# Low-rank projection as f32 matmuls of 64 columns over the raw blocks of x, three blocks of x in halves

## Chip, cores and metric

The kernel runs on all 8 cores of one Trainium2 chip. Each core computes 128 of the 1024 rows of the output, from its own inputs; the cores exchange nothing. The metric is the device time in microseconds (us) of the slowest core, as a median over runs.

## What is computed

One block of a streaming encoder with two gated branches. The change concerns the first branch's forget gate: a projection of the normalised input to 16 numbers per row (`a_lr`), and from these the gate of 512 channels.

```python
hn = rmsnorm(h, norm_mix[l])                 # x * rsqrt(mean(x^2) + eps) * norm_mix
proj = hn @ w_in[l]
(gq, gk, gv, gg, ga, sq, sk, sv, gate_a, gate_b) = jnp.split(proj, split_at, axis=-1)   # ga: 16 columns
...
log_alpha = jax.nn.log_sigmoid((a_lr @ w_alpha2) + b_alpha) / GLA_TAU     # a_lr = ga, w_alpha2: 16 x 512
cum = jnp.cumsum(log_alpha.reshape(kshape), axis=2)
k_to_end = kf * jnp.exp(total[:, :, None] - cum)
```

Everything after that (chunked linear attention, a sliding-window attention, two gates, an output projection, a squared-ReLU MLP) is untouched.

## The kernel before

It is written out engine by engine, with semaphores. A core holds the transposed x of its 128 rows and of the 896 rows ahead of them as eight blocks of 128 features by 1024 rows, f32, 512 KB each (`raw_piece(x_at(k))`, tile `w_raw`). Products that need nearly full precision are made of `float32r` matmuls: a number is split into a high part (`..._hi`, rounded by ACT) and the rest (`..._lo`, by DVE), and `three` (L1031 to L1033) issues hi*hi, hi*lo and lo*hi. All weights come as pieces of 512 KB through the same kind of buffer, are split by `high` on ACT (L510) and `low` on DVE (L748), and are used by PE in the order of a list, `STEPS`.

The stage that the change touches is the first 43 us. The DMA queue of SP fetches x blocks and first weight pieces into the six buffers of `w_raw`; the seventh and later loads wait until the block that a buffer held is no longer read. For each block k, ACT writes `xg_hi` = round(x * norm_mix) (L532/L534; the first two blocks, `HALVED = 2`, in two halves of 512 rows, so that work can begin sooner) and x squared (L516); DVE writes `xg_lo` = x * norm_mix - xg_hi (L785/L789) and adds the squares up (L769). PE then issues, for each block, `low_rank(k)` and, up to block 4, that block's part of the first K projection (`first_block` or `k_block`, six matmuls over 512 rows each); blocks 5 to 7 of the low rank come in one run, and then their K parts. Behind that stand the second K projection ("K1", 48 matmuls) with `squares` (L1070, two plain f32 matmuls) in it, two tiny ones (L1077, L1078), and the `STEPS`.

`low_rank(k)` (L1061) is four f32r matmuls: the stationary operand `wa_both` has 128 columns (4 copies of the high and the low part of the 16 columns of the weight), the moving one is `xg_hi`, then `xg_lo`, in two halves of 512 rows. It waits for the conversions. The result, 128 partitions by 1024 rows in banks 0 and 1, is multiplied by the row scale (L806), split again into `a_low` (partitions 0 to 63 rounded, 64 to 127 the rest, L562 and L811), and is the moving operand of the four Z steps, two f32r matmuls over 128 partitions each (L1134), against `w_a2`, whose partitions hold the high and the low part of `w_alpha2` in turn.

The same program has plain f32 matmuls elsewhere, each of which the profile shows as two records: `squares`, and in the steps SC, KE, KV (L1269: 64 partitions of input, 256 moving columns), OG and PV (L1310: 64 stationary columns, 512 moving columns, outputs alternately on partitions 0 to 63 and 64 to 127). The scores (step S) are f32r with 64 partitions of input, for `r = 0` partitions 0 to 63 and for `r = 1` partitions 64 to 127, `three` matmuls for the one and then `three` for the other.

Of the kernel before, what the change touches and what calls it, by code (L numbers as in the profile page):

```python
# [52 lines left out]
GATE_B = GATE_A + D_MODEL  # L53


C_MIX, C_MLP, C_BA, C_GN, C_QN, C_KN, C_SINK, C_ALL = 0, 8, 16, 20, 22, 23, 24, 40

N_ID, N_DIST, N_CAUSAL, N_ALL = 0, 128, 384, 512

# [74 lines left out]


X_BEFORE = 1
HALVED = 2


def x_at(k):  # L140

    return k if k < X_BEFORE else k + 1
# [71 lines left out]
def program(nc, xt, xh, x_own, consts, wt, wga, wa2, params, out):  # L214
    with ExitStack() as ctx:
# [85 lines left out]

        with ExitStack() as region:
            sb("hold_ac1", [P, a_floats + c_floats], F32, region)
            wa_both = sb("wa_both", [P, KB, WA_ROWS, 2, RANK], F32R, region)
            wa_raw = sb("wa_raw", [P, KB, RANK], F32, region)
            x_sqs = sb("x_sqs", [P, KB, SEQ], F32, region)
            wa2_raw = sb("wa2_raw", [P, GLA_HEADS * DK], F32, region)
# [33 lines left out]
        w0_in, w0_hi, w0_lo, x_hi_half, x_lo_half = (sem("w0_in"), sem("w0_hi"), sem("w0_lo"), sem("x_hi_half"),  # L341
                                                     sem("x_lo_half"))
        const_set = sem("const_set")
        wa_hi, wa_lo, wa2_hi, wa2_lo = sem("wa_hi"), sem("wa_lo"), sem("wa2_hi"), sem("wa2_lo")
        raw_in = [sem(f"raw_in{i}") for i in range(len(HOMES))]
        hi_done, lo_done = sem("hi_done"), sem("lo_done")
        piece_done, own_done = sem("piece_done"), sem("own_done")
# [1 line left out]

        x_hi, x_sq = sem("x_hi"), sem("x_sq")  # L350
        x_lo, x_add = sem("x_lo"), sem("x_add")
        alow_pe, rs_pe, rs_ln, rs_exp = sem("alow_pe"), sem("rs_pe"), sem("rs_ln"), sem("rs_exp")
        alow_mul, alow_hi = sem("alow_mul"), sem("alow_hi")
        alow_done, rscol_pe, rscol_done, xo_done = sem("alow_done"), sem("rscol_pe"), sem("rscol_done"), sem("xo_done")
        k_out = sem("k_out")
# [84 lines left out]
        @block.sync  # L440
        def _(sp):
            stream = {x_at(k): ("x", k) for k in range(KB)}
            stream.update({w_at(m): ("w", m) for m in range(PIECES)})
            weights_at = 0
            history = {FIRST[s]: s[1] for s in STEPS if s[0] == "G"}
            for n in range(KB + PIECES):
                if n == 1:
                    sp.dma_start(wa_raw[:], wga).then_inc(wga_in, 16)
                    sp.dma_start(raw_piece(n)[:, 0:HALF], wt[0][:, 0:HALF]).then_inc(w0_in, 16)
                    weights_at = 1  # L450
                    continue
                if n == 3:
                    sp.dma_start(raw_piece(1)[:, HALF:], wt[0][:, HALF:]).then_inc(raw_in[raw_slot(1)], 16)
                kind, i = stream[n]
                if kind == "x":
                    src = xt[i]
                elif i in history:
                    src = xh[history[i]]
                else:
                    src = wt[weights_at]  # L460
                    weights_at += 1
                before = raw_before(n)
                home = HOMES[raw_slot(n)][0]
                if before is None and home == "gates":
                    sp.wait_ge(piece_done, end_of(("K", 3)))
                elif before is None and home in ("tail", "probT0", "act_o0"):
                    sp.wait_ge(piece_done, end_of(("G", 7)))
                elif before is None and home == "gt":
                    sp.wait_ge(piece_done, end_of(("V", 1, 2, 4)))
                elif before is None and home == "state":  # L470
                    sp.wait_ge(og_pe, 2)
                elif before is None and home == "prob":
                    sp.wait_ge(pt_pe, 2 * KV_HEADS)
                elif before is None and home == "probT":
                    sp.wait_ge(pv_pe, 2)
                elif before is None and home == "act_o":
                    sp.wait_ge(piece_done, end_of(("BG", 1, 2, 4)))
                elif before is None:
                    pass
                elif stream[before][0] == "x":  # L480
                    wait_square(sp, stream[before][1])
                    sp.wait_ge(x_lo, stream[before][1] + 1)
                else:
                    wait_lo(sp, stream[before][1])
                size = PIECE if kind == "x" else piece_size(i)
                sp.dma_start(raw_piece(n, size), src).then_inc(raw_in[raw_slot(n)], 16)

            sp.wait_ge(out_done, len(OUT_PARTS))
            sp.dma_start(out[:, OUT_PARTS[-1]], out_tok[:, OUT_PARTS[-1]]).then_inc(stored, 16)
            sp.wait_ge(stored, len(OUT_PARTS) * 16)  # L490
# [11 lines left out]
        def _(act):  # L502
# [42 lines left out]
            a.activation(xo[0][:], xg[0][:, :, 0:P].bitcast(F32), ACT.Copy).then_inc(xo_done, 1)  # L545
            high(2)
            act.wait_ge(wa2_in, 16)
            a.activation(w_a2[:], wa2_raw[:], ACT.Copy).then_inc(wa2_hi, 1)
            high(3)
            act.wait_ge(x_lo, KB)  # L550
            a.activation(xo[1][:], xg[1][:, :, 0:P].bitcast(F32), ACT.Copy).then_inc(xo_done, 1)
# [7 lines left out]
            for g in range(2):  # L559
                c = slice(g * HALF, (g + 1) * HALF)  # L560
                act.wait_ge(alow_mul, g + 1)
                a.activation(a_low[:, c], t_e[:, 1, c], ACT.Copy).then_inc(alow_hi, 1)  # L562

            def softplus(h):

# [176 lines left out]
        def _(dve):  # L742
# [8 lines left out]
            def k_evict(h):  # L751
# [3 lines left out]
                v.tensor_tensor(k_raw(h)[:], pair(k_banks(h)), rs_x[:], ALU.mult).then_inc(k_out, 1)  # L755

            dve.wait_ge(wga_in, 16)
            wa_rep = wa_raw[:].unsqueeze(2).to_broadcast([P, KB, WA_ROWS, RANK])
            v.tensor_copy(wa_both[:, :, :, 0], wa_rep).then_inc(wa_hi, 1)
            dve.wait_ge(wa_hi, 1)  # L760
            v.tensor_tensor(wa_both[:, :, :, 1], wa_rep, wa_both[:, :, :, 0].bitcast(F32),
                            ALU.subtract).then_inc(wa_lo, 1)

            def add(k):

# [28 lines left out]
            for j in range(3, KB):  # L794
                add(j)
            dve.wait_ge(wa2_hi, 1)
            for r in (slice(32, 64), slice(96, 128)):
                v.tensor_tensor(w_a2[r, :], wa2_raw[r, :], w_a2[r, :].bitcast(F32), ALU.subtract).then_inc(wa2_lo, 1)
            low(2)
            low(3)  # L800

            dve.wait_ge(alow_pe, 1)
            dve.wait_ge(rs_exp, 1)
            for g in range(2):
                c = slice(g * HALF, (g + 1) * HALF)
                v.tensor_tensor(t_e[:, 1, c], ps[:, g, :], t_a[:, c], ALU.mult).then_inc(alow_mul, 1)  # L806
            r = slice(64, 128)
            for g in range(2):
                c = slice(g * HALF, (g + 1) * HALF)
                dve.wait_ge(alow_hi, g + 1)  # L810
# [215 lines left out]
        def _(pe):  # L1026
# [26 lines left out]

            def low_rank(k):

                cut = wa_both[:, k].rearrange("p w s r -> p (w s r)")
                for part, (done, half) in enumerate(((x_hi, x_hi_half), (x_lo, x_lo_half))):
                    for g in range(2):
                        c = slice(g * HALF, (g + 1) * HALF)
                        pe.wait_ge(half if k < HALVED and g == 0 else done, k + 1)  # L1060
                        ins = t_.matmul(ps[:, g, :], cut, xg[part][:, k, c], start=k == 0 and part == 0,  # L1061
                                        stop=k == KB - 1 and part == 1)
                if k == KB - 1:
                    ins.then_inc(alow_pe, 1)

            def squares():

# [12 lines left out]
            pe.wait_ge(const_set, 2)  # L1080
            for _ in range(WARM):
                t_.matmul(ps[:, 7, 0:P], ones[:], ones[:], start=True, stop=True)
            pe.wait_ge(wa_lo, 1)
            def k_block(h, g, k):
                c = slice(g * HALF, (g + 1) * HALF)
                return three(ps[:, k_banks(h) + g, :], weights(FIRST[("K", h)], k, P), (xg[0][:, k, c], xg[1][:, k, c]),
# [2 lines left out]
            def first_block(k):  # L1089

                w = weights(0, k, P)
                o = [ps[:, k_banks(0) + g, :] for g in range(2)]
                x = [[xg[part][:, k, g * HALF:(g + 1) * HALF] for g in range(2)] for part in range(2)]
                pe.wait_ge(w0_hi, 1)
                for g in range(2):
                    t_.matmul(o[g], w[0], x[0][g], start=k == 0, stop=False)
                for g in range(2):
                    t_.matmul(o[g], w[0], x[1][g], start=False, stop=False)
                pe.wait_ge(w0_lo, 1)
                for g in range(2):  # L1100
                    t_.matmul(o[g], w[1], x[0][g], start=False, stop=False)

            for k in range(KB):
                low_rank(k)
                if k < HALVED:
                    first_block(k)
                elif k < K_WITH_LOW:
                    wait_lo(pe, 0)
                    for g in range(2):
                        k_block(0, g, k)  # L1110
            for k in range(K_WITH_LOW, KB):
                for g in range(2):
                    ins = k_block(0, g, k)
            ins.then_inc(piece_done, 1)
# [8 lines left out]
            for step in STEPS:  # L1123
                name, i = step[0:2]
                m0 = FIRST[step]
                if name == "Z":
                    if i == 0:
                        rs_columns()
                        pe.wait_ge(alow_done, 2)
                        pe.wait_ge(wa2_lo, 2)  # L1130
                    else:
                        pe.wait_ge(z_min, i)
                    for g in range(2):
                        ins = t_.matmul(ps[:, 4 + g, :], w_a2[:, i * DK:(i + 1) * DK], a_low[:, g * HALF:(g + 1) * HALF],  # L1134
                                        start=True, stop=True)
                    ins.then_inc(z_pe, 1)
                elif name in ("EX", "QN"):
# [300 lines left out]
```

## Time and profile before

| what | us |
| --- | --- |
| median of 3 runs | 349.53 (348.73 to 391.8) |
| the profiled execution's own time | 349.02 |
| its span on the slowest core (core 7) | 347.2 (other cores 345.5 to 347.0) |
| PE busy in the span | 339.0 (98%) |
| DVE, ACT busy | 278.7 (80%), 247.1 (71%) |
| granted TensorE clock | 0.999 to 1.000 on every core |
| DMA, mean | 240 GB/s, 83.21 MB |

The span runs from the first instruction to the last on that core; about 1.8 us of the execution lie around it. PE is TensorE's matmuls, PEld its weight loads, DVE VectorE, ACT ScalarE, SP the engine whose queue issues the loads. A matmul's recorded length contains the time in which it drains, so consecutive records overlap; what a matmul costs in a stream is the distance from its start to the next one's. L12 is line 12 of the kernel before.

### The profile page before, as it was taken

To read this page: it belongs to the slowest core of one execution; us is meant where nothing else is said; L and a number is where in the kernel's file an instruction comes from. 1 tells how busy PE (TensorE), PEld (TensorE's weight loads), DVE (VectorE), ACT (ScalarE), POOL (GpSimd) and SP (SyncE) were. 2 spreads that over 40 slices of the span, in tenths; PEclk is the share of its full clock that TensorE was granted. 3 is DMA by queue.
4 is the path that set the end of the run, shared out by engine and by line. 5 is a ranking of instruction groups with operands and counts; after the bars stand their busy time and mean duration, and the time that the engine had idled before them with its cause. 6 is when DMAs were issued, how large, how long until landed. Compare 5 with 4: busy or idle time off the path is not lost.

```text
span 347.2 us, 4412 instructions; the slowest of 8 cores (345.5 to 347.2 us)
## 1 busy us (share of the span) xinstructions
PE 339.0 (98%) x1612; PEld 271.2 (78%) x1612; DVE 278.7 (80%) x336; ACT 247.1 (71%) x335; POOL 1.0 (0%) x7
## 2 busy tenths in 40 slices
PE   7899999999999999999999999999999999999996
PEld 6567788888788888888887578687878888888884
DVE  2599699877986575557589975989999989998893
ACT  4796769757974464533959688877889888888870
POOL 0000000000000000000000000000000000000000
PEclk9999999999999999999999999999999999999999
DMA  8999443350998745659629999999999999999601
GB/s 183 296 268 279 134 121 125 121 171 4 265 328 249 258 178 164 185 185 297 203 86 270 338 318 337 329 334 340 319 328 327 318 338 325 328 330 333 215 2 60
DMA packets 23781, 83.21 MB, mean 240 GB/s; under 512 B 2768, under 2 KB 3152, under 8 KB 23760
## 3 DMA queue, kind: packets, MB, share of 16 engines
q1 hardware_dynamic: 22896, 81.47, 73.8%
q10 hardware_dynamic: 864, 1.46, 1.4%
q8 instruction: 13, 0.21, 0.2%
q14 instruction: 8, 0.07, 0.1%
HBM read 82.40 MB, written 0.52 MB: 239 GB/s over the span
## 4 chain that ended last, share of the span: by engine, by line
PE 85%; DVE 8%; DMA 3%; ACT 1%; SPq 1%; issue 1%; DVEq 0%
PE ps L1031 26%; PE ps L1033 25%; PE ps L1032 25%; DVE w_lo L748 5%; DMA w_raw<-xt 3%; PE ps L1310 1%; PE ps L1300 1%; PE ps L1333 1%; PE ps L1177 1%; ACT xg_hi L534 1%; PE ps L1281 1%; PE ps L1278 1%; PE ps L1134 1%; PE ps L1061 1%; PE ps L1269 1%
## 5 line engine op out<-in xcount | busy, mean ns | idle before, releaser
L748 DVE TENSOR_TENSOR w_lo<-w_raw,w_hi 128x1024 fp32r<-128x1024 f32 (+1 forms) x63 | 73.7, 1208 | 7.0 <-ACT w_hi L510 7.0
L510 ACT ACTIVATE w_hi<-w_raw 128x1024 fp32r<-128x1024 f32 (+1 forms) x63 | 64.8, 1045 | 16.9 <-PE ps L1033 16.8
L748 DVE TENSOR_TENSOR w_lo<-w_more,w_hi 128x1024 fp32r<-128x1024 f32 x41 | 48.6, 1221 | 0.1
L510 ACT ACTIVATE w_hi<-w_more 128x1024 fp32r<-128x1024 f32 x41 | 43.3, 1063 | 7.6 <-PE ps L1033 7.5
L748 DVE TENSOR_TENSOR w_lo<-w_gt,w_hi 128x1024 fp32r<-128x1024 f32 x32 | 37.9, 1221 | 2.9 <-ACT w_hi L510 2.9
L1031 PE MATMUL ps<-w_hi,xo_hi 128*128 128x512 f32 x96 | 38.8, 404 | 0.0
L510 ACT ACTIVATE w_hi<-w_gt 128x1024 fp32r<-128x1024 f32 x32 | 33.6, 1063 | 5.9 <-PE ps L1033 5.7
L1032 PE MATMUL ps<-w_lo,xo_hi 128*128 128x512 f32 x96 | 37.6, 392 | 0.0
L1033 PE MATMUL ps<-w_hi,xo_lo 128*128 128x512 f32 x96 | 37.6, 391 | 0.0
L1031 PE MATMUL ps<-w_hi,act_h_hi 128*128 128x512 f32 x64 | 26.0, 405 | 0.4 <-DVE act_h_lo L1001 0.4
L1031 PE MATMUL ps<-w_hi,act_u_hi 128*128 128x512 f32 x64 | 25.3, 395 | 0.0
L1033 PE MATMUL ps<-w_hi,act_h_lo 128*128 128x512 f32 x64 | 25.1, 392 | 0.0
L1033 PE MATMUL ps<-w_hi,act_u_lo 128*128 128x512 f32 x64 | 25.1, 392 | 0.0
L1032 PE MATMUL ps<-w_lo,act_h_hi 128*128 128x512 f32 x64 | 25.0, 390 | 0.0
L1032 PE MATMUL ps<-w_lo,act_u_hi 128*128 128x512 f32 x64 | 24.9, 389 | 0.0
L1031 PE MATMUL ps<-xg_hi,w_hi 128*128 128x512 f32 x60 | 24.2, 403 | 0.0
L1032 PE MATMUL ps<-xg_lo,w_hi 128*128 128x512 f32 x60 | 23.7, 395 | 0.0
L1033 PE MATMUL ps<-xg_hi,w_lo 128*128 128x512 f32 x60 | 23.7, 395 | 0.0
L1031 PE MATMUL ps<-kend,w_hi 128*128 128x512 f32 x56 | 22.3, 399 | 0.0
L673 ACT ACTIVATE gt_hi<-ps,cols 128x512 fp32r<-128x512 f32 x8 | 5.5, 691 | 23.3 <-PE ps L1033 23.3
L1032 PE MATMUL ps<-kend,w_hi 128*128 128x512 f32 x56 | 22.1, 394 | 0.0
L1033 PE MATMUL ps<-kend,w_lo 128*128 128x512 f32 x56 | 22.1, 394 | 0.0
(224 smaller groups left out, 688.9 us busy)
## 6 DMA issues: line engine op xcount, KB each, us to landing
w_raw<-wt SPq DMA_DIRECT2D x57, 512.0 KB, 7.2
w_more<-wt SPq DMA_DIRECT2D x41, 512.0 KB, 17.2
w_gt<-wt SPq DMA_DIRECT2D x32, 512.0 KB, 14.8
w_gates<-wt SPq DMA_DIRECT2D x9, 512.0 KB, 4.7
w_raw<-xt SPq DMA_DIRECT2D x8, 512.0 KB, 8.3
w_raw<-xh SPq DMA_DIRECT2D x6, 448.0 KB, 6.7
w_gates<-xh SPq DMA_DIRECT2D x2, 448.0 KB, 8.3
w_raw<-wt SPq DMA_DIRECT2D x2, 256.0 KB, 6.4
```

The lines of the kernel that those rows point to most:

```text
L510: a.activation(w_hi[:, m % SLOTS, 0:size], raw_piece(n, size), ACT.Copy).then_inc(hi_done, 1)
L534: a.activation(xg[0][:, k, c], raw_piece(x_at(k))[:, c], ACT.Copy, scale=cols[:, C_MIX + k:C_MIX + k + 1]).then_inc(x_hi, 1)
L673: a.activation(gt[0][:, i], ps[:, 2 + i % 2, :], ACT.Copy, scale=cols[:, C_MIX + i:C_MIX + i + 1]).then_inc(g_hi, 1)
L748: v.tensor_tensor(w_lo[:, s, 0:size], raw_piece(w_at(m), size), w_hi[:, s, 0:size].bitcast(F32), ALU.subtract).then_inc(lo_done, 1)
L1031: t_.matmul(o, x[0], w[0], start=start, stop=False)
L1032: t_.matmul(o, x[0], w[1], start=False, stop=False)
L1033: return t_.matmul(o, x[1], w[0], start=False, stop=stop)
L1061: ins = t_.matmul(ps[:, g, :], cut, xg[part][:, k, c], start=k == 0 and part == 0, stop=k == KB - 1 and part == 1)
L1134: ins = t_.matmul(ps[:, 4 + g, :], w_a2[:, i * DK:(i + 1) * DK], a_low[:, g * HALF:(g + 1) * HALF], start=True, stop=True)
L1177: ins = t_.transpose(blocks(6 + j // 4)[:, j % 4], t_e[:, i % 2, (j + 1) * P:(j + 2) * P], ident)
L1269: ins = t_.matmul(ps[:, 4 + h // 2, h % 2 * DV:(h % 2 + 1) * DV], ke_tok[:, h], v_tok[0:CHUNK, h], start=True, stop=True)
L1278: t_.matmul(o, masked[:, h], v_tok[:, h], start=True, stop=False, skip_group_check=True)
```

## The change

The low rank no longer uses the split of x. DVE makes one table, `wa_rows`: the 16 columns of the weight times `norm_mix`, in plain f32, four copies, so 64 columns. `low_rank(k)` is two plain f32 matmuls (two halves of 512 rows) of the raw block of x against 64 columns, into partitions 0 to 63. It waits for the block's load alone, and counts `low_done`, which SP now also waits for before it loads over a block. The K matmuls take over the waits for `xg_hi` and `xg_lo` that `low_rank` held. Behind it, `a_low` and `w_a2` have 64 partitions instead of 128; which copies of `w_a2` are the high part and which the rest comes from two columns of signs in `cols`, in two DVE operations instead of two. Three blocks of x are converted in halves instead of two.

```diff
-HALVED = 2
+HALVED = 3
+LOW_ROWS = 4 * RANK
...
-            wa_both = sb("wa_both", [P, KB, WA_ROWS, 2, RANK], F32R, region)
+            wa_rows = sb("wa_rows", [P, KB, WA_ROWS, RANK], F32, region)
...
                 elif stream[before][0] == "x":
+                    sp.wait_ge(low_done, stream[before][1] + 1)
                     wait_square(sp, stream[before][1])
                     sp.wait_ge(x_lo, stream[before][1] + 1)
...
-            a.activation(w_a2[:], wa2_raw[:], ACT.Copy).then_inc(wa2_hi, 1)
+            a.activation(w_a2[0:LOW_ROWS], wa2_raw[0:LOW_ROWS], ACT.Copy).then_inc(wa2_hi, 1)
...
-                a.activation(a_low[:, c], t_e[:, 1, c], ACT.Copy).then_inc(alow_hi, 1)
+                a.activation(a_low[0:LOW_ROWS, c], t_e[0:LOW_ROWS, 1, c], ACT.Copy).then_inc(alow_hi, 1)
...
             dve.wait_ge(wga_in, 16)
-            wa_rep = wa_raw[:].unsqueeze(2).to_broadcast([P, KB, WA_ROWS, RANK])
-            v.tensor_copy(wa_both[:, :, :, 0], wa_rep).then_inc(wa_hi, 1)
-            dve.wait_ge(wa_hi, 1)
-            v.tensor_tensor(wa_both[:, :, :, 1], wa_rep, wa_both[:, :, :, 0].bitcast(F32),
-                            ALU.subtract).then_inc(wa_lo, 1)
+            dve.wait_ge(cols_in, 16)
+            v.tensor_tensor(wa_rows[:], wa_raw[:].unsqueeze(2).to_broadcast([P, KB, WA_ROWS, RANK]),
+                            cols[:, C_MIX:C_MIX + KB].unsqueeze(2).unsqueeze(3).to_broadcast([P, KB, WA_ROWS, RANK]),
+                            ALU.mult).then_inc(wa_set, 1)
...
-            for r in (slice(32, 64), slice(96, 128)):
-                v.tensor_tensor(w_a2[r, :], wa2_raw[r, :], w_a2[r, :].bitcast(F32), ALU.subtract).then_inc(wa2_lo, 1)
+            r = slice(0, LOW_ROWS)
+            v.tensor_scalar(wa2_raw[r], wa2_raw[r], cols[r, C_SIGN + 1:C_SIGN + 2], None, ALU.mult).then_inc(wa2_part, 1)
+            dve.wait_ge(wa2_part, 1)
+            v.scalar_tensor_tensor(w_a2[r], w_a2[r].bitcast(F32), cols[r, C_SIGN:C_SIGN + 1], wa2_raw[r], ALU.mult,
+                                   ALU.add).then_inc(wa2_lo, 1)
...
-                cut = wa_both[:, k].rearrange("p w s r -> p (w s r)")
-                for part, (done, half) in enumerate(((x_hi, x_hi_half), (x_lo, x_lo_half))):
-                    for g in range(2):
-                        c = slice(g * HALF, (g + 1) * HALF)
-                        pe.wait_ge(half if k < HALVED and g == 0 else done, k + 1)
-                        ins = t_.matmul(ps[:, g, :], cut, xg[part][:, k, c], start=k == 0 and part == 0,
-                                        stop=k == KB - 1 and part == 1)
-                if k == KB - 1:
-                    ins.then_inc(alow_pe, 1)
+                wait_raw(pe, x_at(k))
+                for g in range(2):
+                    ins = t_.matmul(ps[0:LOW_ROWS, g, :], wa_rows[:, k].rearrange("p w r -> p (w r)"),
+                                    raw_piece(x_at(k))[:, g * HALF:(g + 1) * HALF], start=k == 0, stop=k == KB - 1)
+                ins.then_inc(low_done, 1)
...
-            pe.wait_ge(wa_lo, 1)
+            pe.wait_ge(wa_set, 1)
...
                 for g in range(2):
+                    pe.wait_ge((x_hi_half, x_hi)[g], k + 1)
                     t_.matmul(o[g], w[0], x[0][g], start=k == 0, stop=False)
                 for g in range(2):
+                    pe.wait_ge((x_lo_half, x_lo)[g], k + 1)
                     t_.matmul(o[g], w[0], x[1][g], start=False, stop=False)
...
                 elif k < K_WITH_LOW:
                     wait_lo(pe, 0)
+                    pe.wait_ge(x_lo, k + 1)
                     for g in range(2):
                         k_block(0, g, k)
             for k in range(K_WITH_LOW, KB):
+                pe.wait_ge(x_lo, k + 1)
                 for g in range(2):
                     ins = k_block(0, g, k)
...
-                        ins = t_.matmul(ps[:, 4 + g, :], w_a2[:, i * DK:(i + 1) * DK], a_low[:, g * HALF:(g + 1) * HALF],
+                        ins = t_.matmul(ps[:, 4 + g, :], w_a2[0:LOW_ROWS, i * DK:(i + 1) * DK],
+                                        a_low[0:LOW_ROWS, g * HALF:(g + 1) * HALF],
                                         start=True, stop=True)
```

What stands where on PE at the start of the program, with the semaphores waited for, before (block 0: low rank, then K; `wa_lo` is the table, `x_hi`, `x_lo` are the conversions):

```order
L1061 MATMUL ps<-xg_hi,wa_both 128x512 [waits x_hi_half,wa_lo]
L1061 MATMUL ps<-xg_hi,wa_both 128x512 [waits x_hi]
L1061 MATMUL ps<-xg_lo,wa_both 128x512 [waits x_lo_half]
L1061 MATMUL ps<-xg_lo,wa_both 128x512 [waits x_lo]
L1096 MATMUL ps<-xg_hi,w_hi 128x512 [waits w0_hi]
```

and the same place now (`raw_in0` is the load of block 0; output of the low rank 64 partitions):

```order
L1063 MATMUL ps<-w_raw,wa_rows 64x512 [waits raw_in0,wa_set]
L1063 MATMUL ps<-w_raw,wa_rows 64x512
L1098 MATMUL ps<-xg_hi,w_hi 128x512 [waits x_hi_half,w0_hi]
L1098 MATMUL ps<-xg_hi,w_hi 128x512 [waits x_hi]
L1101 MATMUL ps<-xg_lo,w_hi 128x512 [waits x_lo_half]
L1101 MATMUL ps<-xg_lo,w_hi 128x512 [waits x_lo]
```

The waits for the conversions have moved from the low rank to the K matmuls behind it, and the low rank has two instructions per block instead of four.

On DVE the program began with these rows (the table in two operations, then the low part of block 0 in halves, then that of the first weights):

```order
L759 CAST wa_both<-wa_raw 128x32x16
L761 TENSOR_TENSOR wa_both<-wa_raw,wa_both 128x32x16
L785 SCALAR_TENSOR_TENSOR xg_lo<-w_raw,cols,xg_hi 128x512
L789 SCALAR_TENSOR_TENSOR xg_lo<-w_raw,cols,xg_hi 128x512
L775 TENSOR_TENSOR w_lo<-w_raw,w_hi 128x512
```

and now begins with:

```order
L762 TENSOR_TENSOR wa_rows<-wa_raw,cols 128x512
L787 SCALAR_TENSOR_TENSOR xg_lo<-w_raw,cols,xg_hi 128x512
L791 SCALAR_TENSOR_TENSOR xg_lo<-w_raw,cols,xg_hi 128x512
L777 TENSOR_TENSOR w_lo<-w_raw,w_hi 128x512
L779 TENSOR_SCALAR neg_sink<-cols 128x16
```

One operation stands ahead of the low part of block 0 instead of two.

## Rows read from the trace of the kernel before

**Rows 1.** The page's part 4: chain that ended last, shares by engine

```profile
PE 85%; DVE 8%; DMA 3%; ACT 1%; SPq 1%; issue 1%; DVEq 0%
```

**Rows 2.** Waits of PE, whole span: total us, times, longest

```profile
PE ps L1061 <- DVE xg_lo L789: 1.2, 3, 0.6
...
PE ps L1317 <- DVE merged L986: 0.6, 1, 0.6
...
PE ps L1031 <- DVE act_h_lo L1001: 0.4, 1, 0.4
```

**Rows 3.** Timeline of PE, 7 to 43 us: start us, length us, instruction

```profile
7.33 0.73 PE L1061 MATMUL ps<-xg_hi,wa_both 128*128 128x512 f32 x2 [1.09 <-DVE wa_both L761]
...
25.81 0.40 PE L1031 MATMUL ps<-xg_hi,w_hi 128*128 128x512 f32 x1
...
33.98 0.39 PE L1033 MATMUL ps<-xg_hi,w_lo 128*128 128x512 f32 x1
...
42.69 0.40 PE L1033 MATMUL ps<-xg_hi,w_lo 128*128 128x512 f32 x1
```

**Rows 4.** Chain that ended last, in order of time: start us, length us, what

```profile
34.37 1.72 PE ps L1070 x4
```

**Rows 5.** Timeline of PE at the f32 matmuls of L1269

```profile
183.83 0.39 PE L1033 MATMUL ps<-w_hi,xo_lo 128*128 128x512 f32 x1
184.15 1.99 PE L1269 MATMUL ps<-v_tok,ke_tok 64*128 64x256 f32 x8
...
186.41 0.40 PE L1032 MATMUL ps<-w_lo,xo_hi 128*128 128x512 f32 x1
```

**Rows 6.** Timeline of PE at the f32 matmuls of 64 columns, L1310

```profile
216.98 0.40 PE L1033 MATMUL ps<-w_hi,act_s_lo 128*128 128x512 f32 x1
217.31 1.94 PE L1310 MATMUL ps<-probT,kv_tok 128*64 128x512 f32 x8
...
219.52 0.39 PE L1032 MATMUL ps<-w_lo,act_s_hi 128*128 128x512 f32 x1
```

**Rows 7.** Timeline of PE at the scores, 64 rows each

```profile
151.68 0.40 PE L1033 MATMUL ps<-kend,w_lo 128*128 128x512 f32 x1
152.00 0.39 PE L1031 MATMUL ps<-kT_hi,qT_hi 64*128 64x256 f32 x2
152.23 0.29 PE L1032 MATMUL ps<-kT_lo,qT_hi 64*128 64x256 f32 x2
...
153.26 0.40 PE L1032 MATMUL ps<-w_lo,xo_hi 128*128 128x512 f32 x1
```

**Rows 8.** Timeline of PE at a Z step (L1134)

```profile
49.60 0.62 PE L1134 MATMUL ps<-a_low,w_a 128*128 128x512 f32 x2
50.05 0.39 PE L1031 MATMUL ps<-w_hi,xo_hi 128*128 128x512 f32 x1
```

**Rows 9.** Timeline of ACT: arrivals of x and squares; idle before in brackets

```profile
9.08 0.72 ACT L532 ACTIVATE xg_hi<-w_raw,cols 128x512 fp32r<-128x512 f32 x1 [0.56 <-DMA w_raw<-xt]
...
12.49 1.15 ACT L534 ACTIVATE xg_hi<-w_raw,cols 128x1024 fp32r<-128x1024 f32 x1 [0.59 <-DMA w_raw<-xt]
15.21 1.15 ACT L534 ACTIVATE xg_hi<-w_raw,cols 128x1024 fp32r<-128x1024 f32 x1 [1.57 <-DMA w_raw<-xt]
...
21.20 2.18 ACT L534 ACTIVATE xg_hi<-w_raw,cols 128x1024 fp32r<-128x1024 f32 x2
...
24.23 2.95 ACT L516 ACTIVATE x_sqs<-w_raw 128x1024 f32<-128x1024 f32 x3
```

**Rows 10.** Timeline of DVE: the table's two ops, x_lo of blocks 0, 6, 7

```profile
6.12 0.43 DVE L759 CAST wa_both<-wa_raw 128x512 fp32r<-128x512 f32 x1 [6.12 <-DMA wa_raw<-wga]
6.58 0.69 DVE L761 TENSOR_TENSOR wa_both<-wa_raw,wa_both 128x512 fp32r<-128x512 f32 x1
...
7.85 0.74 DVE L789 SCALAR_TENSOR_TENSOR xg_lo<-w_raw,cols,xg_hi 128x512 fp32r<-128x512 f32 x1
...
22.71 2.48 DVE L789 SCALAR_TENSOR_TENSOR xg_lo<-w_raw,cols,xg_hi 128x1024 fp32r<-128x1024 f32 x2
```

More of the change, by code:

```diff
@@ L53 @@
 GATE_B = GATE_A + D_MODEL
-C_MIX, C_MLP, C_BA, C_GN, C_QN, C_KN, C_SINK, C_ALL = 0, 8, 16, 20, 22, 23, 24, 40
+C_MIX, C_MLP, C_BA, C_GN, C_QN, C_KN, C_SINK, C_SIGN, C_ALL = 0, 8, 16, 20, 22, 23, 24, 40, 42
 N_ID, N_DIST, N_CAUSAL, N_ALL = 0, 128, 384, 512
@@ L343, in program @@
         const_set = sem("const_set")
-        wa_hi, wa_lo, wa2_hi, wa2_lo = sem("wa_hi"), sem("wa_lo"), sem("wa2_hi"), sem("wa2_lo")
+        wa_set, low_done, wa2_hi, wa2_part, wa2_lo = (sem("wa_set"), sem("low_done"), sem("wa2_hi"), sem("wa2_part"),
+                                                      sem("wa2_lo"))
         raw_in = [sem(f"raw_in{i}") for i in range(len(HOMES))]
@@ L351, in program @@
         x_lo, x_add = sem("x_lo"), sem("x_add")
-        alow_pe, rs_pe, rs_ln, rs_exp = sem("alow_pe"), sem("rs_pe"), sem("rs_ln"), sem("rs_exp")
+        rs_pe, rs_ln, rs_exp = sem("rs_pe"), sem("rs_ln"), sem("rs_exp")
         alow_mul, alow_hi = sem("alow_mul"), sem("alow_hi")
@@ L796, in _ @@
             dve.wait_ge(wa2_hi, 1)
-            for r in (slice(32, 64), slice(96, 128)):
-                v.tensor_tensor(w_a2[r, :], wa2_raw[r, :], w_a2[r, :].bitcast(F32), ALU.subtract).then_inc(wa2_lo, 1)
+            r = slice(0, LOW_ROWS)
[3 more added lines that the diff above has]
+                                   ALU.add).then_inc(wa2_lo, 1)
             low(2)
             low(3)
-            dve.wait_ge(alow_pe, 1)
+            dve.wait_ge(low_done, KB)
             dve.wait_ge(rs_exp, 1)
@@ L805, in _ @@
                 c = slice(g * HALF, (g + 1) * HALF)
-                v.tensor_tensor(t_e[:, 1, c], ps[:, g, :], t_a[:, c], ALU.mult).then_inc(alow_mul, 1)
-            r = slice(64, 128)
+                v.tensor_tensor(t_e[r, 1, c], ps[r, g, :], t_a[r, c], ALU.mult).then_inc(alow_mul, 1)
+            r = slice(2 * RANK, LOW_ROWS)
             for g in range(2):
@@ L1129, in _ @@
                         pe.wait_ge(alow_done, 2)
-                        pe.wait_ge(wa2_lo, 2)
+                        pe.wait_ge(wa2_lo, 1)
                     else:
@@ L1406 @@
     twice = lambda v: np.tile(f(v)[0], 2)[:, None]
+    sign = np.where(np.arange(P) % (2 * RANK) < RANK, 1.0, -1.0)[:, None].astype(np.float32)
     params = np.ascontiguousarray(np.concatenate(
         [by_block(norm_mix, KB), by_block(norm_mlp, KB), by_block(b_alpha, GLA_HEADS), by_block(gla_norm, 2),
-         twice(swa_q_norm), twice(swa_k_norm), np.repeat(f(swa_sinks)[0][HEAD_OF][None], P, axis=0)], axis=1))
+         twice(swa_q_norm), twice(swa_k_norm), np.repeat(f(swa_sinks)[0][HEAD_OF][None], P, axis=0),
+         sign, (1 - sign) / 2], axis=1))
     q, s = np.arange(P)[:, None], np.arange(P)[None, :]
```

## Prediction

> **What bounds the kernel now.** I read the page's chain first: PE holds 85% of what ended last [rows 1]. The waits of PE come next. Behind the first 26 us they are two, 0.6 us for `merged` and 0.4 us for `act_h_lo`, and ahead of that the low rank waits for `xg_lo` [rows 2]. So from block 7 on PE works without a stop to the end, apart from 1.0 us, and what the first stage ends later the whole kernel ends later; the reader is to see that no later wait is there to swallow it. The 8% of DVE in the chain change that little: there DVE works hand in hand with PE, which waited those 1.0 us for it.
>
> The stage itself is read from PE's timeline [rows 3] and the chain in order of time [rows 4]. The 36 f32r matmuls from 25.81 to 33.98 us start 8.17/35 = 0.2334 us apart: that is the price of one over 512 columns. The stage runs from 7.33 us to the end of the second K projection, 42.69 + 0.23 = 42.92 us, so 35.6 us. In it are 96 K matmuls, 32 of the low rank and `squares`: 128 x 0.2334 + 1.72 = 31.6 us. The other 4.0 us are idle time, nearly all ahead of 26 us, while x arrives and is split. That is all that the change can win on PE.
>
> **The change, part by part.**
>
> *The price of an f32 matmul.* `squares` are two f32 matmuls of 128 columns over 512, four records in the profile, and take 1.72 us [rows 4]: 0.43 us a record, 0.86 us a matmul. With 64 columns there is one place, L1310: four matmuls, eight records, between 216.98 + 0.23 and 219.52 - 0.23 us, 2.08 us in all [rows 6]. Eight times 0.43 would be 3.44 us, so there two records ran side by side: 0.43 us a matmul. So the bounds are 0.43 and 0.86 us, and the question is which two ran together. The scores answer it [rows 7]: `three` issues L1031, L1032, L1033 on partitions 0 to 63 and then the same on 64 to 127, but the trace has L1031 twice, then L1032 twice: PE brought forward the matmul that uses the other half of the array. L1310 also goes to the two halves in turn (output partitions 0 to 63, then 64 to 127). The counterpart is L1269: four f32 matmuls, all on input partitions 0 to 63. Its eight records take from 184.06 to 186.18 us [rows 5], 2.12 us for 8 records of 256 columns, which at half of 0.43 us are 1.72 us one after another; side by side they would be 0.86 us. The new `low_rank` writes partitions 0 to 63 with both halves of a block, so it is like L1269. I take 0.86 us, 1.72 us per block where four f32r matmuls took 0.93 us. Over eight blocks: 13.76 - 7.47 = +6.3 us.
>
> *The change of shape.* What is left in these groups is a price for going in and out of half an array: L1310 2.08 - 4 x 0.43 = 0.36 us [rows 6], L1269 2.12 - 1.72 = 0.40 us [rows 5], the scores 153.26 - 0.23 - 151.91 = 1.12 us less six pairs of 0.117 us, 0.42 us [rows 7]. `squares`, full width among full width, pay nothing: from 33.98 to 42.69 us stand 30 matmuls and `squares`, 30 x 0.2334 + 1.72 = 8.72 us, which is the whole distance [rows 3, 4]. The low rank goes in and out six times (blocks 0 to 4, and 5 to 7 in one run): 6 x 0.36 = +2.2 us; below, nothing, if it hides in a wait.
> The Trainium skill, "TensorEngine Tiling (Array Packing)", Key Properties, says that changing the tiling mode drains TensorE; this trace agrees, at 0.36 to 0.42 us a round trip.
>
> *The Z steps.* They now use 64 partitions of `a_low` and `w_a2`, so they leave the full array too. Today two matmuls take 50.05 - 49.60 = 0.45 us and nothing beside [rows 8]. Three of the four stand among full-width matmuls: 3 x 0.39 = 1.2 us; the first follows the tiny matmuls of one partition (L1077, L1078) and has part of the price already, so 0.2 us. Sum +1.4 us; the bounds are 0 and 1.6.
>
> *What is won.* The low rank needs only a loaded block. To see whether PE still idles I lay the stage out anew. The table is one DVE operation instead of two. The first began at 6.12 us with its data's landing, the second at 6.58 and took 0.69 us [rows 10]; an operation like the second, begun at 6.12, makes the table ready near 6.85 us with the step to PE, where PE began at 7.33. Block 0 takes 0.36 + 1.72 us to 8.94 us, its six K matmuls (1.40 us) to 10.3; each further block is 3.5 us, so the low ranks of blocks 1 to 4 begin at 10.3, 13.8, 17.3, 20.8 us, that of blocks 5 to 7 at 24.2 us. Blocks 1, 2 and 3 arrive at 9.08, 12.49 and 15.21 us, and the last two are already being split from 21.20 us [rows 9]: always over a microsecond early. The K matmuls need `xg_lo`: that of block 0 ended at 8.6 us before and comes 0.46 us sooner, against 8.94; those of blocks 6 and 7 end at 25.2 us [rows 10], against 29.7 us when block 5's K begins. So PE has no idle time left: the 4.0 us are won, and 0.46 us at the start.
>
> *What costs nothing.* `HALVED = 3` gives block 2 to PE sooner, but its K part comes at 15.9 us and DVE is done by then: its cover is the low rank of the same block, and without it 0.4 us are at stake. The `w_a2` operations on DVE are two, as before. The scale chain from `squares` to `a_low` takes as long as before and starts as much later as K1 ends later, under the rest of K1. SP's new wait for `low_done`: for block 0 it ends near 8.7 us, when `xg_lo` ended before (8.6). For blocks 5 to 7 it ends at 26.3, 28.0 and 29.7 us instead of with their squares (24.23 to 27.2 us [rows 9]); behind it in SP's queue are three weight pieces, the first of them used behind the Z step that today stands at 49.60 us [rows 8]. Cover: well over 10 us; ACT splits in order, DVE behind it, and only if both missed that would PE wait.
>
> *Sum.* Stage: 96 x 0.2334 + 32 records x 0.43 + 1.72 + 2.2 = 40.1 us from 6.85, so its end moves from 42.92 to 46.9 us, +4.0. With the Z steps +5.4 us. Made against the execution's own 349.02 us (1.8 us of it outside the span) that is 354.4 us. The median of the runs shown, 349.53 us, is 0.5 us above that execution; on it the change is +1.4%.
>
> **The rivals.**
>
> *Two records side by side.* If the low rank got the 0.43 us that L1310 has, a block would take 0.86 + 0.36 us, PE would wait for `xg_lo` and arrivals again, and laid out as above (low rank of 5 to 7 from 21.7 us, K from 24.6) K1 would end at 41.7 us, 1.2 us sooner than today. With the Z steps: 349.2 us, not slower. For it is the row of the same shape [rows 6]; against it that those pairs lie on two halves of the array and L1269, on one, has none [rows 5]. It decides from about 0.5 us a matmul down: 16 x 0.34 us give back the 5.4 us, as far as no wait comes in their place.
> The Trainium skill, "TensorEngine Tiling (Array Packing)", Column Tiling, promises up to twofold for 64 columns; by the rows of this trace that holds where two matmuls lie on different halves, which no pair of the new low rank does.
>
> *No price for the shape.* If entering half the array hid behind the weight loads, the 2.2 and 1.4 us would fall away: 350.8 us. Against it, three groups that show it each time [rows 5 to 7].
>
> *Weight loads in the open.* If a record on one half could not load its weights under the one before it, each of the 26 that follow another would pay its own entry, half a round trip, 26 x 0.18 = 4.7 us: 359 us, over 2% slower. Against it, L1269, whose eight records leave 0.40 us over in all [rows 5].
>
> *Weights late.* SP's later loads, or ACT and DVE in a new order behind `squares`, put a wait on PE at the first `STEPS`: 1 to 3 us, 356 to 357 us. For it that three loads go out 1 to 2.5 us later; against it the cover of over 10 us.
>
> **How the numbers follow.** The forecast 0.70, with a range of its own from 353 to 356 us (a round trip at 0.3 to 0.42, the Z steps 0.8 to 1.6, noise 0.5). Side by side 0.08, no price for the shape 0.10, weight loads in the open 0.07, weights late 0.05. The range 350.5 to 356.8 us takes in the case without a price for the shape and most of the late weights, and leaves out the pairs, the loads in the open and tails, about 0.2. A difference of 2%, about what a measurement of this kernel can tell from no change, is reached at 349.53 x 1.02 = 356.5 us: slower 0.13 (loads in the open 0.07, half of the late weights, the forecast's tail 0.04), faster 0.01, within 0.86.
>
> **What would show it.** In the changed kernel's PE timeline each lone low rank should be four records 0.43 us apart, no two starting together, with 0.1 us more at its entry and twice at its exit; blocks 5 to 7 twelve in a row. PE should have no wait between 7 and 43 us. K1 should end near 47 us, and each Z step should take some 0.4 us more. Pairs of records, an idle PE ahead of `xg_lo`, or a K1 that ends by 44 us would make the step on the price wrong; a wait for `w_lo` behind K1 that on the loads.

## The result, and the profile after

The changed kernel takes 356.4 us (356.39, 356.41 and 358.57 us) beside 349.0 us of the kernel before (348.70 to 349.53); the ratio is 1.023 (95% interval 1.0206 to 1.0252), slower. Forecast were 354.4 us, at most 356.8, with a chance of 0.13 for slower. In other executions, and on cores 2 to 5 of the changed kernel's profiled one, TensorE was granted less than its full clock for part of the time (0.92 on average on those cores), which hides the effects looked for, so these times are of executions at full clock, and I read cores at full clock, here core 7 (0.999).

The waits of PE over the whole span of core 7, to be held against [rows 2]:

```profile
PE ps L1083 <- POOL ones L500: 1.0, 1, 1.0
PE ps L1063 <- DVE wa_rows L762: 0.8, 1, 0.8
PE ps L1323 <- DVE merged L991: 0.5, 1, 0.5
PE ps L1036 <- DVE act_h_lo L1006: 0.3, 1, 0.3
```

The first is the wait of the very first matmuls. No wait for x is left in the first stage, and none for a weight piece behind it. The table that PE waits for at the start, in DVE's timeline:

```profile
6.37 0.69 DVE L762 TENSOR_TENSOR wa_rows<-wa_raw,cols 128x512 f32<-128x512 f32 x1 [6.37 <-DMA wa_raw<-wga]
```

PE's timeline of core 7 (start us, length us, instruction): the first blocks, the run of blocks 5 to 7, `squares`, the last matmul of K1, the second Z step, the first matmul with `act_s`, the last one ahead of the f32 matmuls of 64 columns, and the first and last with `act_u`, to be held against [rows 3, 6, 8]:

```profile
7.12 1.93 PE L1063 MATMUL ps<-w_raw,wa_rows 128*64 128x512 f32 x4 [0.78 <-DVE wa_rows L762]
...
10.58 1.93 PE L1063 MATMUL ps<-w_raw,wa_rows 128*64 128x512 f32 x4
...
24.41 5.36 PE L1063 MATMUL ps<-w_raw,wa_rows 128*64 128x512 f32 x12
29.70 0.50 PE L1036 MATMUL ps<-xg_hi,w_hi 128*128 128x512 f32 x1
...
38.21 1.88 PE L1071 MATMUL ps<-x_sqs,ones 128*128 128x512 f32 x4
...
46.69 0.40 PE L1038 MATMUL ps<-xg_hi,w_lo 128*128 128x512 f32 x1
...
53.64 0.40 PE L1038 MATMUL ps<-w_hi,xg_lo 128*128 128x512 f32 x1
53.97 0.72 PE L1139 MATMUL ps<-a_low,w_a 64*128 64x512 f32 x2
54.62 0.50 PE L1036 MATMUL ps<-w_hi,xo_hi 128*128 128x512 f32 x1
...
218.30 0.48 PE L1036 MATMUL ps<-w_hi,act_s_hi 128*128 128x512 f32 x1
...
222.35 0.39 PE L1038 MATMUL ps<-w_hi,act_s_lo 128*128 128x512 f32 x1
...
275.57 0.39 PE L1036 MATMUL ps<-w_hi,act_u_hi 128*128 128x512 f32 x1
...
350.65 0.39 PE L1038 MATMUL ps<-w_hi,act_u_lo 128*128 128x512 f32 x1
```

A block takes 10.58 - 7.12 = 3.46 us: four records of 0.43 us, six K matmuls, and 0.34 us for the shape. K1's last matmul starts at 46.69 instead of 42.69 us [rows 3], so the stage ends 4.00 us later, as forecast. The matmul ahead of the f32 ones of 64 columns is 222.35 - 216.98 = 5.37 us later [rows 6]: forecast were 5.4. But the end is 6.9 us later. The rest arises where nothing was edited. In the kernel before, the first matmul with `act_s` and the last stage, from the first matmul with `act_u` to the last, read:

```profile
212.99 0.48 PE L1031 MATMUL ps<-w_hi,act_s_hi 128*128 128x512 f32 x1
...
269.82 0.39 PE L1031 MATMUL ps<-w_hi,act_u_hi 128*128 128x512 f32 x1
...
333.19 0.40 PE L1032 MATMUL ps<-w_lo,act_u_hi 128*128 128x512 f32 x1
...
343.73 0.40 PE L1033 MATMUL ps<-w_hi,act_u_lo 128*128 128x512 f32 x1
```

The last stage is 343.73 - 269.82 = 73.91 us there and 350.65 - 275.57 = 75.08 us in the changed kernel, with the same matmuls. The 46 steps from 333.19 to 343.73 us are 0.2291 us each; in the changed kernel the same 46 (339.93 to 350.65 us) are 0.2330 us. Every core that had full clock shows it.

### The profile page after: what moved, and what is told of

Its sections match the earlier page's. It is cut to its first block, busy times and chain, and to the rows that moved or that the text cites. A ratio compares the mean times of both kernels' runs of the same rounds, so it can differ in the third digit from the quotient of the medians.

```text
span 373.7 us, 4419 instructions; the slowest of 8 cores (353.5 to 373.7 us)
## 1 busy us (share of the span) xinstructions
PE 368.4 (99%) x1612; PEld 288.3 (77%) x1612; DVE 279.3 (75%) x336; ACT 248.4 (66%) x336; POOL 1.0 (0%) x7
## 4 chain that ended last, share of the span: by engine, by line
PE 94%; DVE 5%; issue 0%; DVEq 0%; POOL 0%; POOLq 0%
PE ps L1036 27%; PE ps L1038 26%; PE ps L1037 26%; PE ps L1063 4%; DVE w_lo L751 3%; PE ps L1083 2%; PE ps L1316 1%; PE ps L1183 1%; PE ps L1306 1%; PE ps L1339 1%; PE ps L1139 1%; PE ps L1287 1%; PE ps L1284 1%; PE ps L1275 1%; PE ps L1098 1%; PE ps L1071 0%
## 5 line engine op out<-in xcount | busy, mean ns | idle before, releaser
L1036 PE MATMUL ps<-w_hi,xo_hi 128*128 128x512 f32 x96 | 42.0, 438 | 0.0
L1037 PE MATMUL ps<-w_lo,xo_hi 128*128 128x512 f32 x96 | 40.5, 422 | 0.0
L1038 PE MATMUL ps<-w_hi,xo_lo 128*128 128x512 f32 x96 | 40.5, 422 | 0.0
L1036 PE MATMUL ps<-xg_hi,w_hi 128*128 128x512 f32 x58 | 25.2, 434 | 0.0
L1036 PE MATMUL ps<-kend,w_hi 128*128 128x512 f32 x56 | 24.6, 439 | 0.0
L1036 PEld LDWEIGHTS ps<-w_hi,xo_hi 128*128 128x128 f32 x96 | 20.2, 210 | 5.5 <-issue 1.6
L1038 PE MATMUL ps<-kend,w_lo 128*128 128x512 f32 x56 | 24.3, 433 | 0.0
L1037 PE MATMUL ps<-kend,w_hi 128*128 128x512 f32 x56 | 24.3, 433 | 0.0
```

What stands on the lines that cost most here:

```text
L1036: t_.matmul(o, x[0], w[0], start=start, stop=False)
L1037: t_.matmul(o, x[0], w[1], start=False, stop=False)
L1038: return t_.matmul(o, x[1], w[0], start=False, stop=stop)
```

## What the experiments asked

*Offsets*: the change adds two columns to `cols` (40 to 42). In the built kernels tiles start at multiples of 32 bytes, so `cols` went from 160 bytes of a partition to 192, and every tile behind it (`xg`, `kend`, all `act_*`) lies 32 bytes further on; `w_hi`, `w_lo` and `xo` lie ahead of it and stay. (These places come from the sizes of the tiles in the kernel, rounded up; the traces show none.) The pace of a matmul would go by where its two operands lie. *Low rank*: the pace would be some later effect of the new low rank (other weights resident, other load times). Beside that, the forecast's terms were to be priced one by one.

### Two unused columns, and other numbers of them

The edit, for the kernel before with 42 columns; the host's array is filled up with zeros. The others put 56, 72 or 104 there, in the kernel before or in the changed one.

```diff
-C_MIX, ..., C_SINK, C_ALL = 0, 8, 16, 20, 22, 23, 24, 40
+C_MIX, ..., C_SINK, C_ALL = 0, 8, 16, 20, 22, 23, 24, 42
```

The first pair, on one chip that granted less clock (before there 364.57 us):

> The kernel before with `cols` widened from 40 to 42 columns and nothing else, two unused columns. Offset theory: about 1.9 us slower than before, 351.0 us, 233 ns per f32r matmul from 220 us on instead of 229. Pace theory: 349.1 us, no change.

Measured 365.36 us, with the pace of the changed kernel: 0.233 us in the last stage, without any of the change. *Low rank* falls as the cause of the pace; the time, beside 364.57, shows little of it.

> The changed kernel with `cols` widened from 42 to 72 columns (30 unused ones), which moves every tile behind it by a further 96 bytes, so that they begin as they did before the change, modulo 128. Offset theory (the two new columns moved the stationary operands of the last stage from a multiple of 64 bytes to 32 beside one, and each f32r matmul there costs 233 ns instead of 229): 354.4 us, 229 ns from 220 us on. Pace theory (the last stage is slower since DVE, ACT and the loads now run in another phase against PE): as the change, 356.4 us, 233 ns.

Measured 369.86 us, and half a miss: the `act_*` group stayed at 0.233 us, but K0, GQ, GB and `kend`, at 0.233 in both kernels, went to 0.229 to 0.230. So it is not the place modulo 128 by itself. The addresses in the built PE instructions suggest the distance from the stationary to the moving tile, modulo 256, and its sign. That was tested next, at full clock (before there 349.08 us):

> The change with 14 unused columns more in the tile cols (56 instead of 42), so that xg, kend and the act tiles lie 64 bytes behind their places in the kernel before, at the same place modulo 256 as the weight tiles and xo; nothing else differs. Offset theory (the pace of a 512-column f32r matmul goes by where the moving tile lies relative to the stationary one): both groups that ran at 233 ns in the changed kernel run at 229 to 230 ns: 768 matmuls with act tiles and others stationary and 360 with xg or kend moving or stationary against w, 1128 x 4 ns = 4.5 us, so 351.5 to 352.5 us where the changed kernel has 356.4, and the last stage from U to the end at 229. Low-rank theory (the last stage is slower because of what the new low rank does to the stages): pace stays 233 there and the time 356. The first stage stays as in the change: K matmuls from 29.7 us on. On a chip that grants less clock the time is hidden and the pace between full-clock matmuls decides.

Measured 351.7 to 352.1 us, ratio 1.007 (1.003 to 1.012): 4.5 us less than the changed kernel, from 14 columns that nobody reads. The 4.5 us are as forecast, but not by its terms, and so partly by luck: both paces fell by 5 to 6 ns, to 227 to 228, instead of by 4.

> The kernel before with 16 unused columns more in cols (56 instead of 40): the same places modulo 256 as the run of the change with 56 columns. Offset theory: the 768 matmuls that had 229 ns in the kernel before keep it, and the 360 that had 233.3 (K, GQ, GB, kend) get 229 to 230: 360 x 4 ns = 1.4 us, so 347.3 to 348.3 us beside 349.0. If only particular pairs of places are fast and not this one: 233 in both groups and 352 to 354 us. The change with the same columns minus this run is then the price of the low rank alone, forecast +4 to +5.4 us.

Measured 345.87 us, ratio 0.9905 (0.9863 to 0.9946): more than forecast, because the pace fell to 0.227 us in both groups, not to 0.229. That is 0.9% less than the kernel before, with an interval that lies below 1, though less than the 2% that the prediction set for a difference. The price of the low rank at equal pace is 351.9 - 345.9 = 6.0 us.

Then the two that should put the changed kernel back and move all tiles together:

> The change with 62 unused columns in cols (104 instead of 42): every tile behind cols lies 256 bytes behind its place in the kernel before, the same place modulo 256, so the change keeps its whole low rank and loses only the side effect of its two columns. Offset theory: act tiles stationary at 229 ns again (768 matmuls), K, GQ, GB, kend at 233 as in the kernel before, and the time 354.2 +- 0.7 us: the 354.4 that was predicted, against 356.4 of the change. Rival (the extra 2 us come from the low rank in another way): 356 to 357 us with a pace of 233 in the last stage.

> The kernel before with an unused tile of 32 bytes ahead of all others: every tile lies 32 bytes on, and the distances between stationary and moving tiles stay. If the pace goes by the distance between the two (modulo 256): as in the kernel before, act tiles at 229 and xg, kend at 233, 349 us. If it goes by the place of each tile itself: another pace in at least one of the groups (229 to 233 or 226.7), and 346 to 353 us.

The edit of the latter:

```diff
+        sb("ahead", [P, 8])
         w_raw = sb("w_raw", [P, RAWS, PIECE])
```

Both paces came out as the distance says; the times, on a chip with less clock, say nothing (370.97 and 365.01 us, before 365.55). The ends of the last stage, in PE's timeline of a core that had its full clock there, of the kernel before with 42 columns (run again on that chip):

```profile
271.96 0.40 PE L1031 MATMUL ps<-w_hi,act_u_hi 128*128 128x512 f32 x1
...
347.04 0.39 PE L1033 MATMUL ps<-w_hi,act_u_lo 128*128 128x512 f32 x1
```

of the changed kernel with 104 columns:

```profile
278.12 0.39 PE L1036 MATMUL ps<-w_hi,act_u_hi 128*128 128x512 f32 x1
...
352.05 0.40 PE L1038 MATMUL ps<-w_hi,act_u_lo 128*128 128x512 f32 x1
```

of the kernel before with every tile 32 bytes on:

```profile
275.51 0.39 PE L1032 MATMUL ps<-w_hi,act_u_hi 128*128 128x512 f32 x1
...
349.41 0.40 PE L1034 MATMUL ps<-w_hi,act_u_lo 128*128 128x512 f32 x1
```

and of the changed kernel with 56 columns:

```profile
273.11 0.39 PE L1036 MATMUL ps<-w_hi,act_u_hi 128*128 128x512 f32 x1
...
346.50 0.39 PE L1038 MATMUL ps<-w_hi,act_u_lo 128*128 128x512 f32 x1
```

The reader is to see 75.08, 73.93, 73.90 and 73.39 us for the same matmuls. All of it together, distance in bytes from the stationary to the moving tile modulo 256 (between -128 and +128), pace in ns from start to start of neighbouring 512-column matmuls on a core at full clock:

| kernel, columns of `cols` | `act_*` stationary, w moving | w stationary, `xg` or `kend` moving | last stage, us |
| --- | --- | --- | --- |
| before, 40 | +64: 229 | -64: 233 | 73.91 |
| changed, 42 | +32: 233 | -32: 233 | 75.08 |
| before, 42 | +32: 233 | -32: 233 | 75.08 |
| changed, 56 | 0: 227 to 228 | 0: 227 to 228 | 73.39 |
| before, 56 | 0: 227 to 228 | 0: 227 to 228 | 73.42 |
| changed, 72 | -64: 233 | +64: 229 to 230 | 75.19 |
| changed, 104 | +64: 229 | -64: 233 | 73.93 |
| before, all tiles 32 on | +64: 229 | -64: 233 | 73.90 |

One cell is not clean: with 72 columns K1 had 233 on half of the cores, so the distance is not the whole account there. The time itself of the two kernels that matter most was tried again:

> The kernel before with two unused columns in cols (42 instead of 40), as in the earlier run on a chip that granted less clock, here to be timed against the kernel before. Offset theory: the 768 matmuls go from 229 to 233 ns, so + 2 to + 3 us: 351 to 352 us where the kernel before has 349. Rival: pace follows the data or the low rank, 349.

> The change with 62 unused columns in cols (104), so that all tiles keep the distances modulo 256 of the kernel before. The pace of 229 in the last stage is shown already on a chip with less clock; here the time on a chip with full clock. If the side effect of the offsets is all that was missing: 354.2 +- 0.7 us, 2 us under the change (356.4) and near the prediction of 354.4. If something else makes the 2 us: 356 or more.

> The kernel before with two unused columns in cols (42). The pace of 233 in the last stage is shown already; here the time on a chip with full clock: about 500 matmuls behind 210 us x 4 ns = 2 us more than the kernel before, 351 to 352 us where that has 349. If the pace is not on the path: 349.

> The change with 62 unused columns in cols, at full clock: 354.2 +- 0.7 us if the side effect of the offsets is all that was missing from the prediction of 354.4; 356 or more if something else is.

> The kernel before with two unused columns in cols, at full clock: 350.5 to 352 us where the kernel before has 349 (the stage from the first matmul with act_s to the end is 1.6 us longer in the change than before, and some more comes ahead of it); 349 if the pace is not on the path.

Each time the chip granted less clock. The changed kernel with 104 columns took 364.05 us beside 358.18 of the kernel before, and 366.56 beside 360.78 (ratio 1.0144, 1.0094 to 1.0194); with its own 370.97 beside 365.55 that is +5.4 to +5.9 us, where the forecast for the low rank was +5.4. That does not tell the two theories apart: with 72 columns, where the last stage keeps its 233 ns, the changed kernel was also +5.3 us on such a chip (369.86 beside 364.57). The kernel before with 42 columns took 366.21, 358.84 and 359.47 us beside 365.55, 358.18 and 360.78: a miss, since the slower pace did not show in those times (the last 0.997, 0.995 to 0.999). What the two columns cost in time is thus shown at full clock alone, by the stage and by the 4.5 us of the 56 columns; a full-clock time of the changed kernel with 104 columns, or of the kernel before with 42, was not obtained.

### The low rank on both halves, and on the full array

The changed kernel with the second half of the rows on partitions 64 to 127, in the low rank and in the Z steps (`a_low` and its DVE and ACT operations with it):

```diff
-ins = t_.matmul(ps[0:LOW_ROWS, g, :], wa_rows[:, k]...
+ins = t_.matmul(ps[g * LOW_ROWS:(g + 1) * LOW_ROWS, g, :], wa_rows[:, k]...
```

> The change with the second half of each block's rows put on output partitions 64 to 127 instead of 0 to 63 (and a_low, w_a2, Z in the same two halves), so that two consecutive matmuls of the low rank lie on different halves of the array. Theory of the prediction (records on different halves run side by side): a block's low rank takes 0.86 us and 0.36 us, the second K projection ends at 41.7 us instead of 46.9, each Z step 0.23 us shorter, 350.3 us in all. Rival (what ran side by side in the old trace are the two records of one matmul, which 64 columns alone bring): no change, 356.4 us.

Measured 364.70 us, with less clock (before 364.57, changed with 72 columns 369.86). PE's timeline of it at blocks 5 to 7, on core 4, at full clock so far:

```profile
20.46 2.80 PE L1065 MATMUL ps<-w_raw,wa_rows 128*64 128x512 f32 x12
23.19 0.50 PE L1038 MATMUL ps<-xg_hi,w_hi 128*128 128x512 f32 x1
```

From the run's start to K it is 2.73 us where the changed kernel has 29.70 - 24.41 = 5.29: two records at a time. The Trainium skill, "TensorEngine Tiling (Array Packing)", Key Properties, has it that different tiles can work in parallel; these rows agree. At full clock, with 56 columns:

> The change with the second half of the rows on partitions 64 to 127 (so that the two halves' low-rank records lie on different columns of the array and the Z steps' on different rows), and cols of 56. If the pairs take half the time of a block as in the run of the two halves (K from block 5 on at 23.2 us instead of 29.7) and both groups run at 229: 347.0 +- 1 us, about 0.5 us under the kernel before with 56 columns and 2 us under the kernel before: faster than both kernels by a little. If the pairs cost something later that the throttled chip hid: 349 to 351 us.

Measured 345.74 us, ratio 0.988 (0.983 to 0.993): 1.2% under the kernel before, again less than 2%, a little under the forecast, and equal to the kernel before with 56 columns (345.87). So the win over the kernel before is that of the offsets; the low rank in pairs neither adds to it nor takes from it.

The shape's price was taken away with all 128 columns and partitions (eight copies of the weight columns, the upper four with weight zero in the second product):

```diff
-WA_ROWS = 4
+WA_ROWS = 8
...
-LOW_ROWS = 4 * RANK
+LOW_ROWS = 8 * RANK
```

> The change with the table in eight copies instead of four, so that the f32 low rank has 128 columns, and with Z over 128 partitions (the upper 64 of the second weight are zero): the same number of f32 passes, but no change of shape. Theory of the prediction (0.36 us per round trip, six in the low rank, 1.4 us in the Z steps): 3.6 us less, and 0.5 us more at the start for the larger table, 353.3 us. If the shape has no price and the price of an f32 matmul is lower at 64 columns: 356.4 us or more.

> The change on 128 columns and with Z steps on 128 partitions (eight copies of the weight columns, the upper four with weight zero in the second product), cols of 56: no shape switch anywhere and no side effect of offsets. Against the change with 56 columns (351.9): the six round trips of 0.36 us in the low rank and 1.2 us of the Z steps go: 351.9 - 2.2 - 1.2 = 348.5 us. Against the kernel before with 56 columns (345.7) what is left is the low rank's passes alone: f32 records of 0.43 us instead of f32r ones of 0.227. If the switch were no cost of its own: 350.8, as with the Z steps alone.

> The change on 128 columns and partitions throughout, cols of 56: against the change with 56 columns (351.9 us) the six round trips of the low rank (6 x 0.36 = 2.2 us) and 1.2 us of the Z steps go: 348.5 us at full clock. If the switches in the low rank lay beside waits: 350.7.

The three took 368.26, 367.0 and 362.13 us on chips with less clock, so their times decide nothing. In the first, the second and third low rank on core 0, at full clock so far, read:

```profile
9.47 1.88 PE L1063 MATMUL ps<-w_raw,wa_rows 128*128 128x512 f32 x4
...
12.59 1.88 PE L1063 MATMUL ps<-w_raw,wa_rows 128*128 128x512 f32 x4
```

A block takes 3.12 us, four records of 0.43 us and six K matmuls with nothing over, where the changed kernel has 3.46: 0.34 us a round trip go with the shape. In the last, cores 0 to 3 had their full clock up to the first matmul with `kend`; from the first low-rank record to there it is 87.2 to 87.3 us, where the changed kernel with 56 columns has 90.3 on every core: -3.1 us, where the forecast's terms up to there are -3.4. The Z steps alone, `a_low` and `w_a2` with zeros on partitions 64 to 127:

```diff
-ins = t_.matmul(ps[:, 4 + g, :], w_a2[0:LOW_ROWS, ...], a_low[0:LOW_ROWS, ...],
+ins = t_.matmul(ps[:, 4 + g, :], w_a2[:, ...], a_low[:, ...],
```

> The change with cols of 56 and the four Z steps on all 128 partitions: a_low and w_a2 have zeros on partitions 64 to 127, set by POOL early, and nothing else differs. It prices the shape switches of the Z steps alone. Forecast of the prediction's step: 3 x 0.39 + 0.2 = 1.4 us less than the change with 56 columns. If switches there lie under waits: no difference. The entries and exits of the first Z step seen in the trace (0.34 us each) should be gone, K to Z0 the same.

Measured 350.8 us, 1.1 less than the changed kernel with 56 columns; from the first low-rank record to the first matmul with `kend` it is 89.1 us instead of 90.3, 1.2 less. Its second Z step, on core 7:

```profile
53.07 0.39 PE L1044 MATMUL ps<-w_hi,xg_lo 128*128 128x512 f32 x1
53.30 0.62 PE L1146 MATMUL ps<-a_low,w_a 128*128 128x512 f32 x2
53.75 0.39 PE L1042 MATMUL ps<-w_hi,xo_hi 128*128 128x512 f32 x1
```

From neighbour to neighbour 0.68 us, where the changed kernel has 54.62 - 53.64 = 0.98: 0.3 us a step. Another 0.1 us stands at the matmul behind: its next one starts 0.34 us later in the changed kernel and 0.23 us later here.

## Why the prediction was right and wrong

- *The price of an f32 matmul*: right. The records stand 0.43 us apart, none in pairs, 1.72 us a block. The rival of pairs was excluded for the right reason: on two halves they came at once.
- *The change of shape*: right, 0.34 us a round trip instead of 0.36. The rival without that price falls by the runs at full width.
- *The Z steps*: right. Forecast +1.4; against the kernel before, PE's matmuls shift by 0.2 us more at the first Z step and by 0.4 us at each of the other three, and the shift grows from 4.00 at K1 to 5.50 us, 0.1 of it by the slower pace of the matmuls with `xg` as stationary operand. Of that 0.2 us go again at the transposes of L1177, where PE of the kernel before lost time: at the first matmul with `kend` it is 5.28 us (93.14 to 98.42). The run on 128 partitions gives 1.1 to 1.2 us back.
- *What is won*: right for core 7, whose PE waits for nothing in the first stage from 7.12 us on. The start came at 7.12 instead of 6.85, since the data of the table landed at 6.37 instead of 6.12; that K1 ends as forecast all the same, at 46.9 us, is in part luck, as the stage itself took 39.8 us instead of 40.1. But the 4.0 us of idle time were those of the slowest core: `squares` began at 34.2 us there and at 33.3 in the median core, and at 38.2 in the changed kernel. On the others less was to be won: on the median core `squares` began 4.9 us later, and with 56 columns in both kernels the low rank cost 6.0 us.
- *What costs nothing*: of the loads behind `low_done` and of `HALVED`, right as far as the waits show; none stands behind K1 but the two of before. They were not tried alone. The rivals with late weights and with weight loads in the open have nothing in the rows for them.
- *The step that failed*: "what the first stage ends later the whole kernel ends later". Ahead of L1310 (217 us) the kernel was 5.37 us late, as summed, and it ended 6.9 us late: from the first matmul with `act_s` to the last with `act_u` it took 343.73 - 212.99 = 130.74 us before and 350.65 - 218.30 = 132.35 after, 1.6 us more. The sum had no term for it: the two columns in `cols` were priced at nothing without a word. Of the 1.6 us, 1.2 lie in the last stage, where two unused columns alone give the kernel before the same 75.08 us; the other 0.4 lie ahead of it, where the matmuls with `act_*` tiles have the same two paces (0.229 and 0.233 us), with the columns alone too, though no run of those has that whole stretch at full clock. With it core 7 comes to 4.0 + 1.3 + 1.6 = 6.9 us, which is how much later its last matmul starts; between the executions' times it is 7.4, as the slowest core of another execution had 354.6 us instead of 354.2.

Had the sum been checked at two places, the trace of before would have shown that there is something to explain: the same f32r matmul over 512 columns cost 0.2334 us in K and 0.2291 us in the last stage.

## What to carry to other kernels

Before pricing unchanged work at zero, ask whether an edit moves its tiles: a small tile allotted ahead of large ones moves them all, and here 8 bytes more in it, 32 with the rounding, made the matmuls of the last stages 4 ns dearer each. Where a stream of equal matmuls has two paces in one profile, find out why; here 16 unused columns took 0.9% off, which the rewritten low rank did in neither form by itself. And idle time read on the slowest core is a bound for that core alone.

## What was not expected of the hardware

The pace of a 512-column f32r matmul at full clock was 227, 229 or 233 ns by the distance of its stationary and moving tile in a partition: 0 gave 227 to 228, +64 bytes 229 to 230 (with 72 columns 233 in K1 on half of the cores), and -64 and both 32s 233; it kept when all tiles were moved by 32. `xo` against w, at distance 0 in every kernel, had a median of 227 to 228 (up to 229 with 72 columns). Why the distance matters was not tried; other distances were not either. On chips that granted less clock the slower pace could not be found in the time, and why is open too.
